# Issuing the next unit's gate and up product ahead of this unit's transposes, and scatters that wait for one sum instead of two

**Profile.** The page is one execution under the profiler, slowest core; times in us unless marked ns, Lnnn a source line. Parts: engine busy times, 40 slices in busy tenths (PEclk is TensorE's granted clock), DMA queues, the critical chain, the costliest instruction groups (busy, mean ns, idle before and its releaser), DMA issues.

```text
span 1355.3 us, 17665 instructions
## 1 busy us (share of the span) xinstructions
PE 1194.2 (88%) x5832; PEld 611.1 (45%) x5832; DVE 488.4 (36%) x1388; ACT 277.8 (20%) x612; POOL 240.2 (18%) x281
## 2 busy tenths in 40 slices
PE   3999999967687878999999999999999998989891
PEld 1677774324342435454344444444444444444340
DVE  2356456034443442345632232323222222222234
ACT  2231342023332224122011111111111111111110
POOL 0200000023323220000021222212121122222220
PEclk9999999968888897999999999999998999999896
DMA  9979999999999998999699999999999999999744
GB/s 372 421 285 345 326 360 324 337 299 346 385 341 379 340 381 308 357 309 366 224 343 316 368 376 385 388 375 376 371 387 343 350 347 354 349 356 363 282 136 141
DMA packets 90941, 457.71 MB, mean 338 GB/s; under 512 B 15560, under 2 KB 17128, under 8 KB 73056
## 3 DMA queue, kind: packets, MB, share of 16 engines
q1 hardware_dynamic: 56960, 347.80, 67.3%
q0 software_dynamic: 28384, 80.43, 19.0%
q10 hardware_dynamic: 5504, 28.32, 6.5%
HBM read 435.13 MB, written 106.77 MB: 400 GB/s over the span
## 4 chain that ended last, share of the span: by engine, by line
PE 47%; DMA 32%; DVE 8%; issue 5%; SPq 4%; ACT 3%; ACTq 1%; POOLq 0%; POOL 0%; DVEq 0%
DMA routed_sum<-reg_w,sidx 24%; PE banks L738 11%; PE banks L1699 7%; PE banks L762 6%; PE banks L571 4%; PE banks L1689 3%; SPq L1533 2%; PE banks L633 2%; DVE reg_s L1955 2%; SPq L1534 2%; PE banks L1866 2%; DMA reg_q<-in_cache_k 1%; PE banks L1824 1%; PE banks L660 1%; ACTq L2250 1%
## 5 line engine op out<-in xcount | busy, mean ns | idle before, releaser
L738 PE MATMUL banks<-reg_q,reg_w 128*128 128x512 f32 (+1 forms) x624 | 233.6, 595 | 3.8 <-issue 2.2
L1456 POOL DMA_INDIRECT routed_sum<-reg_w,sidx x64 | 97.7, 1526 | 408.2 <-ACT reg_w L1320 148.5
L762 PE MATMUL banks<-reg_q,reg_w 128*128 128x512 f32 (+1 forms) x360 | 149.4, 640 | 16.0 <-ACT reg_w L1317 8.1
L738 PEld LDWEIGHTS banks<-reg_q,reg_w 128*128 128x128 f32 (+1 forms) x624 | 90.9, 167 | 128.2 <-issue 128.2
L1149 DVE SCALAR_TENSOR_TENSOR reg_w<-banks,small,reg_w 128x256 f32<-128x256 f32 x50 | 24.2, 484 | 271.1 <-ACT reg_w L1312 271.1
L1312 ACT ACTIVATE reg_w<-banks 128x256 f32<-128x256 f32 x50 | 19.2, 383 | 390.4 <-PE banks L738 390.4
L738 PE MATMUL banks<-hT,reg_w 128*128 128x512 f32 (+1 forms) x208 | 92.0, 595 | 0.0
L1699 PE MATMUL banks<-hT,reg_q 128*128 128x260 f32 x384 | 88.0, 388 | 3.9 <-DVE mod L1921 2.3
L738 PE MATMUL banks<-reg_s,reg_w 128*128 128x512 f32 (+1 forms) x192 | 84.8, 595 | 1.0 <-issue 1.0
L762 PEld LDWEIGHTS banks<-reg_q,reg_w 128*128 128x128 f32 (+1 forms) x360 | 51.4, 174 | 71.2 <-issue 60.4
L1699 PEld LDWEIGHTS banks<-hT,reg_q 128*128 128x128 f32 x384 | 73.6, 193 | 15.4 <-issue 4.3
(11 more groups left out here) (373 smaller groups left out, 1474.5 us busy)
## 6 DMA issues: line engine op xcount, KB each, us to landing
reg_q<-in_w_gate_up SPq DMA_DIRECT2D x39, 2048.0 KB, 29.5
reg_q<-in_w_down SPq DMA_DIRECT2D x39, 1024.0 KB, 31.5
out_win_k_s<-in_win_k SPq DMA_DIRECT2D x8, 4094.0 KB
hT<-in_w_gate_up SPq DMA_DIRECT2D x13, 2048.0 KB, 31.5
reg_s<-in_w_gate_up SPq DMA_DIRECT2D x12, 2048.0 KB, 30.4
out_win_v_s<-in_win_v ACTq DMA_DIRECT2D x6, 4094.0 KB
reg_w<-in_w_ada SPq DMA_DIRECT2D x11, 2048.0 KB, 15.0
reg_w<-in_w_down SPq DMA_DIRECT2D x13, 1024.0 KB, 30.4
```

The source lines that it names most:

```text
L738: last = mm(pb[j % 2][of, :], lhsT=xT[:, j % 2, k, of], rhs=wgu[LOAD[p] % NBUF][:, k, :], start=(k == 0), stop=(k == KC - 1))
L762: last = mm(pb[6 + hh][of, :], lhsT=aT[:, j % 2, c, of], rhs=down_w(LOAD[p] % NBUF, c)[:, hh * 512:hh * 512 + 512], start=(c == 0), stop=( ...
L1456: nc.gpsimd.indirect_dma_start(rsum[n], bass.IndirectOffsetOnAxis(ap=idx[0:of.stop - of.start, :], axis=0), y[of, u, :], None, bounds_chec ...
```

**Starting point.**

| | before |
|---|---|
| median of 3 runs | 1358.61 us |
| profiled execution, its own time | 1357.07 us |
| its span | 1355.3 us |
| TensorE matmul busy | 1194.2 us (88%) |
| VectorE busy | 488.4 us (36%) |
| ScalarE busy | 277.8 us (20%) |
| GpSimd busy | 240.2 us (18%) |
| chain that ended last: TensorE, DMA | 47%, 32% |
| of it, scatters into the sums (DMA) | 24% |
| DMA moved | 457.71 MB, mean 338 GB/s |
| gate and up weights, issue to landing (largest group) | 29.5 us median |

**Reference program.**

```
def expert_block(args):
    xt, gt = args
    a = jax.nn.silu(jnp.einsum('td,edf->tef', xt, w_gate)) * jnp.einsum('td,edf->tef', xt, w_up)
    return jnp.einsum('tef,efd->td', a * gt[..., None], w_down)
...
x = x + gt2 * _moe(h2, ...)     # D = 1024, 64 experts of width 256
```

**Modification.** TensorE issues up(j+1) before turn_act(j), and turn_rows(j+2) after it; the row numbers (`ids`) run four units ahead instead of three. ScalarE, VectorE and SyncE follow that order. A scatter waits for the earlier scatters into its own sum only, and the copies into `y` wait for the landing of the scatters of two units before directly, without `y_free`.

```diff
-AHEAD = 3
+AHEAD = 4
...
+        def landed_sums(a, j):
+
+            return scattered[a], 16 * (ZEROS + added(a, LOAD[UNITS[j][-1]] + 1))
...
# TensorE
+            ids(2)
             turn_rows(0)
+            up(0)
+            turn_rows(1)
+            ids(3)
             for j in range(NU):
-                up(j)
                 if j + 1 < NU:
-                    turn_rows(j + 1)
+                    up(j + 1)
                 turn_act(j)
+                if j + 2 < NU:
+                    turn_rows(j + 2)
                 if j + AHEAD < NU:
                     ids(j + AHEAD)
                 down(j)
...
# VectorE: gated(j) is the gate product, copy_rows_b(j) the copy of half the turned rows
                 if j + AHEAD < NU:
                     onehot(j + AHEAD)
-                dve.wait_ge(sg_set, j + 1)
-                dve.wait_ge(gidx_set, j + 1)
-                V.scalar_tensor_tensor(out=act2[:, u, :], in0=pb[u][:, F:2 * F], scalar=gate[:, a:a + 1], in1=sg[:, u, :],
-                                       op0=ALU.mult, op1=ALU.mult).then_inc(act_set, 1)
                 if j + 1 < NU:
-                    dve.wait_ge(xg_turned, 2 * j + 4)
-                    V.tensor_copy(xT[:, 1 - u, 4:8, :].rearrange("p a b -> p (a b)"), pb[3][:, :]).then_inc(xTb_set, 1)
-                dve.wait_ge(y_free, j + 1)
+                    gated(j + 1)
+                if j + 2 < NU:
+                    copy_rows_b(j + 2)
+                for n in range(2 if j >= 2 else 0):
+                    dve.wait_ge(*landed_sums(n, j - 2))
                 V.tensor_copy(sidx1[u], gidx1[a]).then_inc(sidx_set, 1)
...
# ScalarE
+                    silu(j + 1)
                 act.wait_ge(a_turned, j + 1)
                 C(aT[:, u, :, :].rearrange("p a b -> p (a b)"), pb[4][:, 0:2 * P]).then_inc(aT_set, 1)
+                if j + 2 < NU:
+                    copy_rows_a(j + 2)
                 act.wait_ge(y_ready, 2 * j + 1)
-                act.wait_ge(y_free, j + 1)
+                for n in range(2 if j >= 2 else 0):
+                    act.wait_ge(*landed_sums(n, j - 2))
                 C(y[:, u, 0:512], pb[6][:, :]).then_inc(yA_set, 1)
...
# SyncE
+            for j in range(-1, NU):
+                if after(j + 1):
+                    sp.wait_ge(gu_ready, j + 2)
+                for n in after(j + 1):
                     gu_of(n)
-                if then:
+                if after(j):
                     sp.wait_ge(y_ready, 2 * j + 2)
-                for n in then:
+                for n in after(j):
                     dn_of(n)
...
# GpSimd
-                before_ = LOAD[UNITS[j][0]]
-                pool.wait_ge(scattered[0], 16 * (ZEROS + added(0, before_)))
-                pool.wait_ge(scattered[1], 16 * (ZEROS + added(1, before_)))
-                pool.sem_inc(y_free, 1)
                 for n, p in enumerate(UNITS[j]):
                     if n:
                         pool.wait_ge(sidx2_set, sum(len(places) - 1 for places in UNITS[:j + 1]))
-                    scatter(u, sidx2[u] if n else sidx1[u], into(LOAD[p]), part(n, UNITS[j]))
+                    a = into(LOAD[p])
+                    pool.wait_ge(scattered[a], 16 * (ZEROS + added(a, LOAD[p])))
+                    scatter(u, sidx2[u] if n else sidx1[u], a, part(n, UNITS[j]))
```

More of the change, by code:

```diff
@@ L472, in program @@
             sem("xg_turned"), sem("xTa_set"), sem("xTb_set"), sem("gu_ready"), sem("sg_set"), sem("act_set"))
-        a_turned, aT_set, y_ready, yA_set, yB_set, y_free, asked = (
-            sem("a_turned"), sem("aT_set"), sem("y_ready"), sem("yA_set"), sem("yB_set"), sem("y_free"), sem("asked"))
+        a_turned, aT_set, y_ready, yA_set, yB_set, asked = (
+            sem("a_turned"), sem("aT_set"), sem("y_ready"), sem("yA_set"), sem("yB_set"), sem("asked"))
         routed_done = sem("routed_done")
@@ L798, in tensor_after @@
             shared_down(4)
-            for j in range(2, AHEAD):
-                ids(j)
+            ids(2)
             turn_rows(0)
+            up(0)
+            turn_rows(1)
+            ids(3)
             for j in range(NU):
-                up(j)
                 if j + 1 < NU:
-                    turn_rows(j + 1)
+                    up(j + 1)
                 turn_act(j)
+                if j + 2 < NU:
+                    turn_rows(j + 2)
                 if j + AHEAD < NU:
@@ L1131, in vector_after, with gated, copy_rows_b @@
             take_ids(2)
-            dve.wait_ge(xg_turned, 2)
-            V.tensor_copy(xT[:, 0, 4:8, :].rearrange("p a b -> p (a b)"), pb[3][:, :]).then_inc(xTb_set, 1)
+            def gated(j):
+                dve.wait_ge(sg_set, j + 1)
+                dve.wait_ge(gidx_set, j + 1)
+                V.scalar_tensor_tensor(out=act2[:, j % 2, :], in0=pb[j % 2][:, F:2 * F], scalar=gate[:, j % AHEAD:j % AHEAD + 1],
+                                       in1=sg[:, j % 2, :], op0=ALU.mult, op1=ALU.mult).then_inc(act_set, 1)
+            def copy_rows_b(j):
+                dve.wait_ge(xg_turned, 2 * j + 2)
+                V.tensor_copy(xT[:, j % 2, 4:8, :].rearrange("p a b -> p (a b)"), pb[3][:, :]).then_inc(xTb_set, 1)
+            copy_rows_b(0)
+            onehot(3)
+            copy_rows_b(1)
+            take_ids(3)
+            gated(0)
             def add_sum(t, n):
@@ L1303, in scalar_after, with copy_rows_a, silu @@
             copy_shared(4)
[L1305 to L1308, removed]
+            def copy_rows_a(j):
+                act.wait_ge(xg_turned, 2 * j + 1)
+                C(xT[:, j % 2, 0:4, :].rearrange("p a b -> p (a b)"), pb[2][:, :]).then_inc(xTa_set, 1)
+            def silu(j):
                 act.wait_ge(gu_ready, j + 1)
@@ L1311, in scalar_after @@
                     act.wait_ge(act_set, j - 1)
-                A(sg[:, u, :], pb[u][:, 0:F], ACT.Silu).then_inc(sg_set, 1)
+                A(sg[:, j % 2, :], pb[j % 2][:, 0:F], ACT.Silu).then_inc(sg_set, 1)
+            copy_rows_a(0)
+            silu(0)
+            copy_rows_a(1)
+            for j in range(NU):
+                u = j % 2
                 if j + 1 < NU:
-                    act.wait_ge(xg_turned, 2 * j + 3)
-                    C(xT[:, 1 - u, 0:4, :].rearrange("p a b -> p (a b)"), pb[2][:, :]).then_inc(xTa_set, 1)
+                    silu(j + 1)
                 act.wait_ge(a_turned, j + 1)
                 C(aT[:, u, :, :].rearrange("p a b -> p (a b)"), pb[4][:, 0:2 * P]).then_inc(aT_set, 1)
+                if j + 2 < NU:
+                    copy_rows_a(j + 2)
                 act.wait_ge(y_ready, 2 * j + 1)
-                act.wait_ge(y_free, j + 1)
+                for n in range(2 if j >= 2 else 0):
+                    act.wait_ge(*landed_sums(n, j - 2))
                 C(y[:, u, 0:512], pb[6][:, :]).then_inc(yA_set, 1)
@@ L1400, in sync_after, with after @@
             dn_of(4)
-            for j in range(NU):
-                then = [n for n in range(NBUF, NE) if UNIT[LOADS[n - NBUF]] == j]
-                if then:
-                    sp.wait_ge(gu_ready, j + 1)
-                for n in then:
+            def after(j):
+                return [n for n in range(NBUF, NE) if UNIT[LOADS[n - NBUF]] == j]
+            for j in range(-1, NU):
+                if after(j + 1):
+                    sp.wait_ge(gu_ready, j + 2)
+                for n in after(j + 1):
                     gu_of(n)
-                if then:
+                if after(j):
                     sp.wait_ge(y_ready, 2 * j + 2)
-                for n in then:
+                for n in after(j):
                     dn_of(n)
```

**After the run.** Run time stayed within half a per cent, down by 0.4%.

The changed kernel takes 1346.80 us (median of 20 runs, 1339.15 to 1352.82) against 1351.88 us for the kernel before in the same series (20 runs, 1346.07 to 1364.08). The ratio is 0.996, with a 95% interval of 0.9943 to 0.9977: faster by 5.1 us, or 0.4%, where 28.6 us were forecast from the 1358.61 us then known.

A forecast was written before the change was run, and what follows sets the result against it. In the routed-expert stage TensorE was taken to bound early rounds and serial scatters the late ones, with DMA engines near their limit. 22 us there plus about 6 us from the last four units gave 1330 us, range 1306 to 1352.

The forecast's parts named there:

- The scatters pace the late rounds: From 920.86 to 1247.62 us: serial scatters set eight 40.85 us rounds; back to 37.83 us is worth 24 us.
- The DMA engines are 0.94 busy there: In the scatter-paced stretch, at 348 GB/s: 0.94 going to 1.00 gives only about 20 us over 327.
- The new order hides the waits for the gate and the copy: Over 50 units: TensorE's waits hidden behind matmuls, 0.3 and 0.4 us a unit, up to 30 us, not counted on.
- the floor taken for the round: Routed-expert stage: with the weights close to the DMA engines' limit, a round can hardly go under 37.8 us.
- About 6 us from the last four units: Last four units, where the sums' additions hold VectorE: the next unit's gate is done earlier, about 6 us, an estimate.
- The way to the slower side: Expert stage: two scatters in flight slow each other and weights; 42 us a round, end near 1370 us; slower given 0.08.

**Why the prediction was wrong.**

The prediction was 1330 us, 1306 to 1352, faster by over 0.5% with 0.83. The kernel takes 1346.8 us where the one before takes 1351.9. That is 0.4% faster (0.2% to 0.6% by the interval): the direction was right, but the measured ratio lies within 0.5%, which had been given 0.09. The time lies within the range, but that says little, since the unchanged kernel's 1351.9 us lies in it too. The gain came out at less than a fifth (28.6 us forecast from the 1358.6 us then known, 5.1 measured).

The main cause: late in the expert stage the weights land late, because the gathers and scatters of tokens load one half of the sixteen DMA engines, and a weight load is done only when its slowest engine is. In the changed kernel this sets a round of three units (four experts) at about 40.8 us; in the kernel before, the scatters that waited for each other took equally long, so that freeing them gained nothing. With an expert's tokens spread over the partitions in place of packed on the first ones, and nothing else changed, the changed kernel falls from 1346.8 to 1309.6 us and the kernel before from about 1351 to 1330.4 us. The change itself is then worth 20.8 us, where with the tokens packed it is worth 5. That the late parts come from a loaded half is inferred from these runs and from the sixteen completions of a load; the trace does not name a completion's engine.

The two profiled executions show how the gain came and went. Unit by unit, the gate and up product of the changed kernel starts 2.3 us ahead at the start of the stage (668.66 against 670.95 us), 15.5 us ahead at 894.57 us, and only 4.7 us ahead at 1007.23 us.

**The scatters pace the late rounds, and letting them wait for their own sum only gives back 3.0 us a round, 24 us in all.** This is the step that failed. The chain of waits did consist of scatters from 920 to 1250 us, but the weights stood just behind them. With the scatter part of the change alone the kernel took 1357.0 against 1351.0 us and the chain held the landing of down weights, 35 to 37 us each, at 40.99 us a round. With the tokens spread, the old serial scatters landed in 10.7 instead of 11.8 us and TensorE paced every round at 37.83 us. Two paths slowed by the same uneven load were almost equally long, and the chain names only the one that ended last. The 24 us were also a little more than there was to gain: TensorE itself kept to 37.83 us a round up to the pair that starts at 973.02 us, and lost 20.1 us in the seven rounds from there to 1257.93 us.

**The DMA engines are 0.94 busy there, so a rise to 1.00 is worth about 20 us.** This failed as well. The share is a mean over 16 engines, and eight parts of a weight load came some 12 us behind the other eight. The changed kernel ran this stretch at a share of 0.91 and 353 GB/s. With the tokens spread it moved 383 GB/s from 950 to 1250 us in place of 358, at a share of 0.99: the room was there, but the change did not open it.

**The new order hides the waits for the gate and the copy, 0.3 and 0.4 us a unit.** This mechanism was right: the waits are gone and a round fell from 37.83 to 36.26 us, 0.52 us a unit, as long as TensorE paced it, up to about 870 us. It was right not to count on it beyond the DMA engines' limit. A round can go under 37.8 us for a while, and with the tokens spread it held 36.27 us up to 950 us; but the seven rounds after that took 37.82 us, at a share of 0.99. So the floor taken for the round was close to what an even load sustained, and what failed is that the packed load would reach it.

**About 6 us from the last four units, where the next unit's gate is done earlier.** Some of it came and part was given back. TensorE's two waits for VectorE's gate there, 1.55 and 0.99 us, are gone. In the profiled executions the changed kernel is 8.1 us ahead at the product before these units (1249.87 against 1257.93 us), 13.3 us at the end of the last down product (1316.2 against 1329.5 us) and 10.4 us at the end. The last two down products now end 4.4 us apart where it was 12.5, and the last scatter has to wait for the one before it, which goes into the same sum. What is left of the 6 us is 2.3.

**The way to the slower side: two scatters in flight slow each other and the weights, TensorE waits for weights and a round takes 42 us throughout.** Half of it came true. TensorE does wait for weights ahead of most pairs, but only from 870 us on, and the round is 40.8 us, no longer than before. With two scatters in flight a scatter did land later (a median of 12.6 us from 950 to 1250 us, 11.3 with the scatters waiting for both sums again), but it was not what lengthened the round, which was 41.25 us with those waits back.

**What to carry to other kernels.**

Before a wait in the chain is costed as a gain, look at what stands right behind it. Here the landing of weights was the sign: in the kernel before, the largest group of gate and up loads took 14.2 us (median) from 700 to 850 us and 36.0 us from 950 to 1250 us. A long landing alone proves nothing, since with the tokens spread it was 22.9 us and held nothing up. A mean DMA share hides how the load is divided; look at how far apart the sixteen completions of a load lie. Where indirect transfers skip empty rows, try to spread the filled rows over the partitions: here that alone took 37 us off the changed kernel and 21 us off the one before.

**What the runs showed of the hardware.**

The sixteen completions of a 2 MB load, 2 us apart at the start of the stage, drifted to 27 us apart within some 300 us, with a step of 12.8 us between the eighth and the ninth, beside gathers and scatters of units whose slots were about half filled. Spreading the rows took the step away (0.4 us); a slope of 23.2 us from the first to the last remained in the changed kernel, and its cause stays open.

Over 300 us the engines moved 383 GB/s at a mean share of 0.99 (384 GB/s at 1.00 in the kernel before with the tokens spread), 7% more than the 358 GB/s that the same transfers reached with the tokens packed.

After TensorE had waited 3.72 us for weights, the granted clock was 0.50 (1.2 GHz) from 1007 to 1012 us and 1.00 (2.4 GHz) again from 1017 to 1025 us. Five of the six pair products that followed a wait for their weights took 8.4 to 10.1 us in place of 7.0; the one after the shortest wait, 1.08 us, took 7.09.
